# A two-layer hybrid encoder on 8 cores: barriers removed, x streamed, and the next layer's norm placed inside the output projection

## The chip, the cores and the metric

The kernel runs on the 8 cores of one Trainium2 chip. Each core takes one of the 8 sequences of the batch and runs the same program on it; nothing passes between cores. The metric is the device time in microseconds (us) of the slowest core, as the median of several executions. PE is TensorE (matmuls), ACT is ScalarE, DVE is VectorE, POOL is GpSimd, SP is SyncE, which only issues DMAs here. POOL issues the weight DMAs too.

## What is computed

Two layers (DEPTH 2) on x of 2048 tokens by 1024 channels, float32 in and out. Cut to what matters:

```python
def hybrid_layer(x, ...):
    h = rms_norm(x, pre_g)
    z = h @ w_in                       # 1024 -> 4608 columns
    q, k, v, g_a, p_in, g_b, s_u, s_v, g_c = jnp.split(z, offsets, axis=-1)
    o = diff_attention(q, k, v, lam)   # 4 heads, two softmax maps each, chunk-causal (chunks of 64)
    y_a = rms_norm(o, subln_g) * (1.0 - lam_init)
    y_b = multi_scale_pool(p_in, ...)  # trailing means over 2, 4, 8, 16 frames, then a 128x128 map per group
    y_c = spatial_gating(s_u, s_v, ...)# gelu(u) * (W_s LN(gelu(v)) + b) on blocks of 128 positions
    ys = stack(y_a, y_b, y_c) * silu(stack(g_a, g_b, g_c))
    branch = einsum('bsnw,nwd->bsnd', ys, w_branch)
    gates = sigmoid(h @ w_merge + b_merge)
    out = sum(gates * branch) @ w_out
    return x + rms_norm(out, post_g)
```

## The kernel before

A small recorder (`Sched`) turns Python calls into instructions. `op` puts an instruction at the end of its engine's queue in the order of the calls and gives it the waits that its tiles need, so the order of the code is the order of each engine, and an instruction that waits holds back everything behind it on its engine. All activations x stay in SBUF (X, 16 tiles of 128 tokens by 1024). HT holds the normalised, transposed x in bf16. Weights come through a ring of three slots (RING, 1152 KB each at most), loaded by POOL; a slot is loaded again when its block is released.

A layer has these stages, with a barrier after most of them (lines 391, 582, 674, 777, 887), at which ACT, DVE, POOL and SP wait until every engine has finished what was recorded before.

- Norm and V (L338 to L386): four tiles at a time, ACT squares a tile and sums it (L340), takes a square root (L343), DVE inverts it (L348) and scales the tile (L353), PE transposes it (8 transposes, L361), ACT copies it to HT (L364). The V projection (L304) of a group of four follows the next group's norm.
- GA and the first head's QK (L292), 24 jobs of 8 matmuls of 512 columns.
- Attention, head by head (L448 to L580). A step is one block of 256 queries against 128 keys: two score matmuls (L467) and a one-row mask matmul on the diagonal (L472), one Exp of 512 columns (L491), four matmuls into the output banks (L504). Scores run two steps ahead in three banks. When a block of queries is done, DVE normalises it out of its two banks (L511 to L528). The next head's QK jobs are put whole between steps (L529 to L538).
- Pooling: the PIN projection, running sums over 1024 columns on DVE (L643, L650), the map (L608), and the GB gate.
- Spatial gating: SV projection with all statistics (L694, L696) taken before one square root (L733), then a loop over 16 tiles in which ACT and DVE finish tile t+1's layer norm (L744 to L749), PE mixes tile t (L761) and DVE multiplies it in (L765, L768), with GC and SU jobs between.
- For each half of the tokens: the merge stage C, 8 blocks of 2 times 36 matmuls (L801, L818), whose products go over DVE and POOL (L824 to L836), and the output projection, two groups of 8 matmuls per tile (L855), the post norm (L860 to L874) and the residual add (L880).

## Time and profile before

| | us |
|---|---|
| three runs | 1691.64, 1691.96, 1754.77 |
| their median | 1691.96 |
| span of the profiled execution, slowest core | 1688.0 |
| spans of the eight cores | 1680.0 to 1688.0 |
| busy time PE, ACT, DVE, POOL in that span | 1480.2, 762.9, 743.5, 340.5 |

The profile is of one execution on the slowest core; its times count from the first instruction. Busy time of PE is modelled, since matmuls overlap, so the distance from one matmul's start to the next tells more than a matmul's own length. "PEclk" is the clock that PE was granted, as a share of 2.4 GHz. The profiled execution's own device time is not known apart from its span; the median of the three runs is 4.0 above it.

### The profile page before, as it was taken

The page shows a single profiled execution, that of the slowest core. Times are in us where ns is not written, and L with a number is a line of the kernel's source. Part 1 is how long each engine was busy: PE and PEld are TensorE (multiplying, and loading weights), DVE is VectorE, ACT ScalarE, POOL GpSimd, SP SyncE. Part 2 cuts the span into 40 slices and gives each one's busy share as a digit, 9 for nine tenths or more (in the row PEclk, how much of TensorE's full clock was granted, in tenths as well). Part 3 has the DMA queues.
Part 4 walks back from the last instruction along what each step waited for, and adds up shares of the span by engine and source line. Part 5 has one row for each costly group of instructions (what it writes and reads, how often), then busy time and mean ns, then how long its engine had stood idle before and what let it go on. Part 6 is the DMA issues. An engine that isn't in the chain of part 4 may idle for free.

```text
span 1688.0 us, 27635 instructions; the slowest of 8 cores (1680.0 to 1688.0 us)
## 1 busy us (share of the span) xinstructions
PE 1480.2 (88%) x8976; PEld 773.3 (46%) x9120; DVE 743.5 (44%) x1490; ACT 762.9 (45%) x1350; POOL 340.5 (20%) x297
## 2 busy tenths in 40 slices
PE   2898898879987999999828998988799989999997
...
GB/s 242 57 25 14 27 26 2 26 1 1 97 29 29 85 65 70 85 85 62 42 59 14 25 14 26 27 2 26 1 14 84 29 33 80 82 103 137 83 79 100
DMA packets 43355, 88.12 MB, mean 52 GB/s; under 512 B 2256, under 2 KB 33744, under 8 KB 39120
## 3 DMA queue, kind: packets, MB, share of 16 engines
...
q8 instruction: 77, 1.26, 0.3%
q10 hardware_dynamic: 288, 0.66, 0.2%
...
## 4 chain that ended last, share of the span: by engine, by line
PE 76%; DVE 9%; issue 6%; ACT 3%; DMA 3%; POOL 2%; SPq 1%; DVEq 0%; ACTq 0%; POOLq 0%
PE PS L292 20%; PE PS L801 20%; PE PS L818 9%; PE PS L504 9%; PE PS L304 7%; PE PS L467 6%; PE PS L855 3%; POOL X L880 1%; DMA X<-x 1%; ACT JA L340 1%; PE PS L472 1%; PE PS L361 1%; DVE OT L874 1%; DVE VN L747 1%; DVE OUN L518 1%
## 5 line engine op out<-in xcount | busy, mean ns | idle before, releaser
L292 PE MATMUL PS<-HT,RING 128*128 128x512 bf16 x1718 | 396.1, 383 | 26.6 <-DVE QK L434 10.4
L491 ACT ACTIVATE PTB<-PS 128x512 bf16<-128x512 f32 x576 | 297.7, 573 | 127.5 <-PE PS L467 105.5
L801 PE MATMUL PS<-HT,RING 128*128 128x512 bf16 x1508 | 344.6, 383 | 6.6 <-DMA RING<-w_c 2.8
L805 ACT ACTIVATE GT<-PS,VPP 128x512 bf16<-128x512 f32 x192 | 131.5, 687 | 347.8 <-PE PS L801 347.7
L292 PEld LDWEIGHTS PS<-HT,RING 128*128 128x128 bf16 x1792 | 173.7, 99 | 224.1 <-issue 34.0
L504 PE MATMUL PS<-VA,PTB 128*128 128x130 bf16 x2176 | 220.9, 222 | 27.4 <-ACT PTB L491 10.4
L801 PEld LDWEIGHTS PS<-HT,RING 128*128 128x128 bf16 x1536 | 151.3, 99 | 189.6 <-issue 11.9
L467 PE MATMUL PS<-QK 128*128 128x256 bf16 (+1 forms) x1152 | 211.4, 270 | 0.0
L504 PEld LDWEIGHTS PS<-VA,PTB 128*128 128x128 bf16 x2176 | 146.1, 98 | 86.8 <-issue 56.7
L824 DVE TENSOR_TENSOR M<-PS,GT 128x512 f32<-128x512 f32 x64 | 44.3, 691 | 257.2 <-ACT GT L805 227.5
L830 POOL TENSOR_TENSOR M<-M 128x512 f32<-128x512 f32 x64 | 80.6, 1259 | 280.0 <-DVE M L827 262.9
L111 POOL DMA_DIRECT2D RING<-w_in_p x22 | 19.5, 889 | 579.5 <-PE PS L472 332.0
L304 PE MATMUL PS<-RING,HT 128*128 128x512 bf16 x500 | 116.6, 394 | 1.6 <-issue 1.3
L855 PE MATMUL PS<-RING,MG 128*128 128x512 bf16 x500 | 110.2, 379 | 0.6
L361 PE MATMUL PS<-IDENT,XS 128*128 128x128 bf16 x256 | 29.5, 287 | 85.3 <-DVE XS L353 40.3
L467 PEld LDWEIGHTS PS<-QK 128*128 128x128 bf16 x1152 | 92.7, 99 | 10.7
L836 POOL TENSOR_TENSOR MG<-M 128x512 bf16<-128x512 f32 x64 | 80.9, 1264 | 61.1 <-DVE M L833 61.1
L833 DVE TENSOR_TENSOR M<-PS,GT 128x512 f32<-128x512 f32 x64 | 44.3, 692 | 97.8 <-POOL M L830 95.9
L614 POOL TENSOR_TENSOR YB<-YB,TMPB 128x512 bf16<-128x512 bf16 x32 | 46.3, 1467 | 202.3 <-ACT TMPB L611 202.2
L304 PEld LDWEIGHTS PS<-RING,HT 128*128 128x128 bf16 x512 | 52.0, 102 | 64.5 <-issue 9.9
L855 PEld LDWEIGHTS PS<-RING,MG 128*128 128x128 bf16 x512 | 50.0, 98 | 60.5
L431 DVE CAST QK<-PS 64x512 bf16<-64x512 f32 x32 | 21.8, 682 | 108.4 <-PE PS L292 108.4
...
## 6 DMA issues: line engine op xcount, KB each, us to landing
...
X<-x SPq DMA_DIRECT2D x16, 512.0 KB, 14.1
...
```

The costliest lines, as they stand in the source:

```text
L292: ins = pe.matmul(out=bank(b), lhsT=W[:, k, col0:col0 + 128], rhs=HTb(k, tb), start=(k == 0), stop=(k == 7))
L304: ins = pe.matmul(out=PS[:, b, 0:n], lhsT=HT[:, k, t * 128:(t + 1) * 128], rhs=W[:, k, 0:n], start=(k == 0), stop=(k == 7))
L361: ins = pe.transpose(out=PT_[:, k, :], in_=XS[:, b, k * 128:(k + 1) * 128], identity=IDENT[:])
L467: ins = pe.matmul(out=Sb[:, m, c0:256], lhsT=QK[:, hb, 2, kt * 128:(kt + 1) * 128], rhs=QK[:, hb, m, qb * 256 + c0:(qb + 1) * 256], start= ...
L491: S.op("act", lambda: act.activation(out=PTB[:, pb_, :, c0:256], in_=Sb[:, :, c0:256], func=AF.Exp, scale=0.125), reads=[bankreg(sb)], wri ...
L504: ins = pe.matmul(out=Ob[:, a, 0:130], lhsT=PTB[:, pb_, m, j * 128:(j + 1) * 128], rhs=VA[:, kt, h, 0:130], start=(kt == 0 and j == 0), st ...
L801: ins = pe.matmul(out=bank(b), lhsT=W[:, (n * 8 + k) * 128:(n * 8 + k + 1) * 128], rhs=HTb(k, tb), start=(k == 0), stop=(k == 7))
L805: S.op("act", lambda n=n, b=b, gi=gi: act.activation(out=GT[:, gi, n, :], in_=bank(b), func=AF.Sigmoid, bias=pp(l, n * 8 + c)), reads=[ban ...
L818: ins = pe.matmul(out=bank(b), lhsT=W[:, o:o + 128], rhs=Yn[:, k, tb * 512:(tb + 1) * 512], start=(k == 0), stop=(k == 3))
L830: S.op("pool", lambda gi=gi: pool.tensor_tensor(out=M0[:, gi, :], in0=M0[:, gi, :], in1=M1[:, gi, :], op=ALU.add), reads=[f"m1_{gi}"], wri ...
L836: S.op("pool", lambda gi=gi, c=c, tbl=tbl: pool.tensor_tensor(out=MG[:, c, tbl * 512:(tbl + 1) * 512], in0=M0[:, gi, :], in1=M1[:, gi, :], ...
L855: ins = pe.matmul(out=bank(b), lhsT=MG[:, k, tl * 128:(tl + 1) * 128], rhs=Wo[hc][:, k, :], start=(k == 0), stop=(k == 7))
```

## The change

Almost every function is written anew; the host's preparation of the weights and the arithmetic of a layer stay, but for the mask, which is now a bias of the Exp. The parts:

1. No barriers. Tiles that share memory (VA and keys with YC, attention buffers with MG) hand over by the last reads and writes of the tiles concerned (`handover`).
2. x is not kept. Each tile is loaded into one of four buffers (XT) when it is needed; the first layer's result goes to DRAM (x1) and is read again.
3. The inverse square root is two POOL instructions, an add of epsilon and a power of -0.5 (`rsqrt`), in place of a square root on ACT and a reciprocal on DVE.
4. The start (L860 to L883) goes tile by tile: norm, transposes, V of the tile before, one GA job, and a QK job on every second tile.
5. Attention is one stream of 288 steps over four heads, with two score banks. After every step `Fill.give` hands out single matmuls of other jobs, in proportion: the next head's QK, and the pooling (`pool_unit`, now 16 units of 512 columns, with the copy out of PSUM on DVE).
6. Diagonal steps have two Exps (one with the mask as bias) and no mask matmul.
7. Spatial gating goes tile by tile, each tile's layer norm complete within `sv`; SU jobs stand before every four tiles; GB and GC are gates after it.
8. In the output projection of layer 0 each tile's post norm is followed at once by the next layer's norm (`prep`) and, two tiles later, its transposes (`turn`); in the second half V jobs of the next layer are handed out between the matmuls. The post norm's scale by `post_g` is one DVE instruction over two banks, after ACT's Square has read them.

```diff
+        while True:
+            if self.cur is None:
+                if not self.q:
+                    return None
+                self.cur = self.q.pop(0)
+            c = next(self.cur, None)
+            if c is not None:
+                return c
+            self.cur = None
+
+    def give(self, cols):
+        self.acc += cols
+        while self.acc > 0:
+            c = self.step()
+            if c is None:
+                self.acc = 0.0
+                return
+            self.acc -= c
...
+    def rsqrt(acc, out, n, reads, writes, tmp):
+        S.op("pool", lambda: pool.tensor_scalar(out=tmp, in0=acc, scalar1=EPS, scalar2=None, op0=ALU.add),
+             reads=reads, writes=[writes + "_e"])
+        S.op("pool", lambda: pool.tensor_tensor(out=out, in0=tmp, in1=NHALF[:, 0:n], op=ALU.pow),
+             reads=[writes + "_e", "nhalf"], writes=[writes])
```
```diff
-              def a_stats(g):
-                  for t in range(4 * g, 4 * g + 4):
-                      S.op("act", lambda t=t: act.activation(out=JA[:], in_=X[:, t, :], func=AF.Square,
-                                                              accum_out=ST2[:, 16 + t:17 + t]),
-                           reads=[f"x{t}"], writes=["ja", f"ss{t}"])
-                  S.op("act", lambda: act.activation(out=ST2[:, 32 + 4 * g:36 + 4 * g], in_=ST2[:, 16 + 4 * g:20 + 4 * g],
-                                                     func=AF.Sqrt, scale=1.0 / D, bias=EPS),
-                       reads=[f"ss{t}" for t in range(4 * g, 4 * g + 4)], writes=[f"sq{g}"])
-
-              def a_recip(g):
-                  S.op("dve", lambda: dve.reciprocal(out=ST2[:, 48 + 4 * g:52 + 4 * g], in_=ST2[:, 32 + 4 * g:36 + 4 * g]),
-                       reads=[f"sq{g}"], writes=[f"rstd{g}"])
-
...
+    def prep(t, xb):
+
+        S.op("act", lambda: act.activation(out=JA[:], in_=XT[:, xb, :], func=AF.Square, scale=1.0 / 32,
+                                           accum_out=SA[:, 0, t:t + 1]), reads=[f"xt{xb}"], writes=["ja", f"sa{t}"])
+        rsqrt(SA[:, 0, t:t + 1], SA[:, 2, t:t + 1], 1, [f"sa{t}"], f"rstd{t}", SA[:, 1, t:t + 1])
+        S.op("dve", lambda: dve.scalar_tensor_tensor(out=XS[:, t % 2, :], in0=XT[:, xb, :], scalar=SA[:, 2, t:t + 1],
+                                                     in1=GPRE[:], op0=ALU.mult, op1=ALU.mult),
+             reads=[f"xt{xb}", f"rstd{t}", "gpre"], writes=[f"xs{t % 2}"])
```
```diff
+        S.dma("pool", "sw", SW[:], sgu_w_d[l], writes=["sw"])
+        S.dma("sp", "lamv", LAMV[:], lam_d[:, l], writes=["lamv"])
+        S.op("dve", lambda: dve.memset(SW[64:128, :, 0:64], 0.0), writes=["sw"])
...
+        for j in range(2):
+            S.op("dve", lambda j=j: dve.scalar_tensor_tensor(
+                out=JL[:], in0=LAMV[:, 2 * j, :], scalar=1.0, in1=LAMV[:, 2 * j + 1, :], op0=ALU.mult, op1=ALU.mult,
+                accum_out=ST[:, j:j + 1]), reads=["lamv"], writes=["jl", f"st_lam{j}"])
+        S.op("act", lambda: act.activation(out=ST[:, 2:4], in_=ST[:, 0:2], func=AF.Exp),
...
+    for t in range(NT):
+        prep(t, xq[t])
+        if t + NX < NT:
+            xq.append(x_load(0, t + NX))
+        if t == 2:
+            layer_consts(0)
+            S.op("dve", lambda: dve.memset(QP[64:128, :, 0, :], 0.0), writes=["qz"])
+            S.op("dve", lambda: dve.memset(QP[0:64, :, 1, :], 0.0), writes=["qz"])
+        run(turn(t, FILLB))
+        if t >= 1:
+            run(v_job(0, t - 1, MAINB))
+        if t >= 4:
+            tb = t // 4 - 1
+            run(ga_job(0, t % 4, tb, MAINB))
+            if t % 2 == 1:
+                run(qk_job(0, 0, (t % 4) // 2, tb, MAINB))
```
```diff
+        emit_S(0)
+        emit_S(1)
+        left = 0
+        for i in range(len(items)):
+            h = items[i][0]
+            if i % per_head == 0:
+                fill = Fill()
+                for g in fills[h]():
+                    fill.add(g)
+                left = fill_cost(h)
+            emit_exp(i)
+            if i + 2 < len(items):
+                if (i + 2) % per_head == 0:
+                    fill.drain()
+                emit_S(i + 2)
+            emit_AV(i)
+            fill.give(left / (per_head - 4))
+        fill.drain()
...
+    def fill_cost(h):
+        return (4096 * (8 if h < 3 else 0) + 4608 * N_POOL[h] + (2048 if h > 0 else 0))
```
```diff
+        def ev(b):
+            if tb == 0 and u > 0:
+                S.op("pool", lambda: pool.memset(PIN[:, pb, 16:32], 0.0), writes=[f"pin{pb}"])
+            S.op("dve", lambda: dve.tensor_copy(out=PIN[:, pb, 32:544], in_=bank(b)), reads=[psr(b)],
+                 writes=[f"pin{pb}"])
+            if tb < 3:
+                S.op("dve", lambda: dve.tensor_copy(out=PIN[:, 1 - pb, 16:32], in_=PS[:, b, 496:512]),
+                     reads=[psr(b)], writes=[f"pin{1 - pb}"])
+            src, sreg = PIN[:, pb, :], f"pin{pb}"
+            sh, i = 1, 0
+            while sh < w:
+                dst, dreg = WW[:, i % 2, :], f"ww{i % 2}"
+                S.op("dve", lambda src=src, dst=dst, sh=sh: dve.tensor_tensor(
+                    out=dst[:, 16:544], in0=src[:, 16:544], in1=src[:, 16 - sh:544 - sh], op=ALU.add),
+                    reads=[sreg], writes=[dreg])
+                src, sreg = dst, dreg
+                sh *= 2
+                i += 1
+            S.op("dve", lambda src=src: dve.scalar_tensor_tensor(
+                out=PL[:, pb, :], in0=src[:, 32:544], scalar=1.0 / w, in1=PIN[:, pb, 32:544],
+                op0=ALU.mult, op1=ALU.subtract), reads=[sreg, f"pin{pb}"], writes=[f"pl{pb}"])
```
```diff
+            def ev(b):
+                S.op("act", lambda: act.activation(out=GV[:, gb, :], in_=bank(b), func=AF.Gelu), reads=[psr(b)],
+                     writes=[f"gv{gb}"])
+                S.op("dve", lambda: dve.bn_stats(out=BST[:, gb, :], in_=GV[:, gb, :]), reads=[f"gv{gb}"],
+                     writes=[f"bst{gb}"])
+                S.op("dve", lambda: dve.bn_aggr(out=MV[:, gb, :], in_=BST[:, gb, :]), reads=[f"bst{gb}"],
+                     writes=[f"mv{gb}"])
+                rsqrt(MV[:, gb, 1:2], SG[:, 1, t:t + 1], 1, [f"mv{gb}"], f"srstd{t}", SG[:, 0, t:t + 1])
+                S.op("dve", lambda: dve.scalar_tensor_tensor(out=SG[:, 2, t:t + 1], in0=MV[:, gb, 0:1], scalar=-1.0,
+                                                             in1=SG[:, 1, t:t + 1], op0=ALU.mult, op1=ALU.mult),
+                     reads=[f"srstd{t}", f"mv{gb}"], writes=[f"snmr{t}"])
+                S.op("act", lambda: act.activation(out=VN[:, nb, :], in_=GV[:, gb, :], func=AF.Identity,
+                                                   scale=SG[:, 1, t:t + 1], bias=SG[:, 2, t:t + 1]),
+                     reads=[f"gv{gb}", f"srstd{t}", f"snmr{t}"], writes=[f"vn{nb}"])
+                S.op("dve", lambda: dve.tensor_tensor(out=VN[:, nb, :], in0=VN[:, nb, :], in1=LNG[:, 0, :],
+                                                      op=ALU.mult), reads=["lng"], writes=[f"vn{nb}"])
+                S.op("dve", lambda: dve.tensor_tensor(out=VNB[:, t % 3, :], in0=VN[:, nb, :], in1=LNG[:, 1, :],
+                                                      op=ALU.add), reads=[f"vn{nb}", "lng"], writes=[f"vnb{t % 3}"])
+            run(proj_tm(l, "SV", t, ev, ALLB))
...
+        for tb in range(4):
+            for c in range(4):
+                su(c, tb)
+            for t in range(4 * tb, 4 * tb + 4):
+                sv(t)
+                if te and t in (1, 2):
+                    run(te.pop(0))
+                if t >= 2:
+                    mix(t - 2)
```
```diff
+    def wo_post(l, t, b, xb):
+        O2 = PS[:, b:b + 2, :]
+        ob = t % 2
+        S.op("act", lambda: act.activation(out=JA[:].rearrange("p (b n) -> p b n", b=2), in_=O2, func=AF.Square,
+                                           scale=1.0 / 32, accum_out=SP_[:, 0, t:t + 1]),
+             reads=[psr(b), psr(b + 1)], writes=["ja", f"pss{t}"])
+        S.op("dve", lambda: dve.tensor_tensor(out=OG[:, ob, :].rearrange("p (b n) -> p b n", b=2), in0=O2,
+                                              in1=GPOST[:].rearrange("p (b n) -> p b n", b=2), op=ALU.mult),
+             reads=[psr(b), psr(b + 1), "gpost"], writes=[f"og{ob}"])
+        rsqrt(SP_[:, 0, t:t + 1], SP_[:, 2, t:t + 1], 1, [f"pss{t}"], f"prstd{t}", SP_[:, 1, t:t + 1])
+        S.op("dve", lambda: dve.scalar_tensor_tensor(out=XT[:, xb, :], in0=OG[:, ob, :], scalar=SP_[:, 2, t:t + 1],
+                                                     in1=XT[:, xb, :], op0=ALU.mult, op1=ALU.add),
+             reads=[f"og{ob}", f"prstd{t}"], writes=[f"xt{xb}"])
...
+        for tl in range(8):
+            t = hf * 8 + tl
+            b = PAIRB.next()
+            gen = wo_mm(l, tl, hf, b)
+            for c in gen:
+                if fill is not None and tl >= 2:
+                    fill.give(per_tile * c / 8192)
+            if tl + 2 < 8:
+                xbs[tl + 2] = x_load(l, hf * 8 + tl + 2)
+            wo_post(l, t, b, xbs[tl])
+            if not last:
+                if tl >= 2:
+                    run(turn(t - 2, FILLB))
+                prep(t, xbs[tl])
...
+        S.handover(YC_R + ["lng"], VA_R + ["va_ones"] + KT_R)
+        layer_consts(n)
+        fill = Fill()
+        for t in range(8):
+            fill.add(v_job(n, t, FILLB))
+        wo_phase(l, 1, fill, 8 * 4096 / 6)
+        fill.drain()
+        run(turn(14, FILLB))
```

Where the order changes, at three places. The first is DVE at the program's start, before the loop's fourth tile: XS is the scaled tile, SW the spatial weights, JL and ST the lambda sums, QK or QP the zeroed halves of the queries, U the V projection's result. Before:

```order
L319 SCALAR_TENSOR_TENSOR JL,ST<-LAMV 128x64
L322 SCALAR_TENSOR_TENSOR JL,ST<-LAMV 128x64
L327 TENSOR_TENSOR ST<-ST 128x1
L329 TENSOR_SCALAR ST<-ST 128x1
L332 MEMSET QK 64x2x2048
L333 MEMSET QK 64x2x2048
L336 MEMSET VA 128x64x2
L348 RECIPROCAL ST<-ST 128x4
L353 SCALAR_TENSOR_TENSOR XS<-X,ST,GREP 128x1024 x4
```

and now:

```order
L394 SCALAR_TENSOR_TENSOR XS<-XT,SA,GPRE 128x1024
L459 MEMSET SW 64x4x64
L460 TENSOR_SCALAR ST<-VPP 128x1
L462 TENSOR_TENSOR ST<-VPP 128x4
L466 SCALAR_TENSOR_TENSOR JL,ST<-LAMV 128x64 x2
L471 TENSOR_TENSOR ST<-ST 128x1
L473 TENSOR_SCALAR ST<-ST 128x1
L866 MEMSET QP 64x2x2048
L867 MEMSET QP 64x2x2048
L411 CAST U<-PS 128x4x128
L394 SCALAR_TENSOR_TENSOR XS<-XT,SA,GPRE 128x1024
```

The constants and the two long memsets stood ahead of the first tile and now stand between the third and the fourth; the memset of SW, which needs SW's DMA, was in the spatial gating stage and now stands there too.

The second is DVE late in the first head of the attention: RS and the rows behind it take a block of queries out of its banks, L610 to L631 are one pooling unit, L646 takes the pooling map out. Before, a block of queries and a QK job only:

```order
L431 CAST QK<-PS 64x512
L434 CAST QK<-PS 64x512
L511 RECIPROCAL RS<-PS 128x4
L513 TENSOR_SCALAR RS<-RS,ST 128x2
L518 TENSOR_SCALAR OUN<-PS,RS 128x128
L521 SCALAR_TENSOR_TENSOR OUN<-PS,RS,OUN 128x128
L525 SCALAR_TENSOR_TENSOR JO,ST<-OUN 128x128
```

and now:

```order
L545 SCALAR_TENSOR_TENSOR JL,SO<-U 128x128 x2
L610 COPY U<-PS 128x512
L613 COPY U<-PS 128x16
L619 TENSOR_TENSOR U<-U 128x528 x4
L625 SCALAR_TENSOR_TENSOR U<-U 128x512
L629 TENSOR_TENSOR T<-U,RCNT 128x16
L631 TENSOR_TENSOR U<-T,U 128x16
L610 COPY U<-PS 128x512
L613 COPY U<-PS 128x16
L619 TENSOR_TENSOR U<-U 128x528 x4
L625 SCALAR_TENSOR_TENSOR U<-U 128x512
L646 TENSOR_SCALAR YB<-PS,VPP,ST 128x512
```

Two whole pooling units stand in DVE's queue ahead of the first map's result and of the next block of queries.

The third is DVE in the spatial gating loop, one tile: LNG are the norm's constants, GV and YC (now U) the mixed tile. Before:

```order
L747 TENSOR_TENSOR VN<-VN,LNG 128x512
L749 TENSOR_TENSOR VNB<-VN,LNG 128x512
L765 TENSOR_TENSOR GV<-PS,LNG 128x512
L768 TENSOR_TENSOR YC<-YC,GV 128x4x128
L747 TENSOR_TENSOR VN<-VN,LNG 128x512
```

and now:

```order
L695 BN_STATS BST<-U 128x6
L697 BN_AGGR MV<-BST 128x2
L700 SCALAR_TENSOR_TENSOR SG<-MV,SG 128x1
L706 TENSOR_TENSOR U<-U 128x512
L708 TENSOR_TENSOR U<-U 128x512
L719 TENSOR_TENSOR U<-PS,U 128x512
L722 TENSOR_TENSOR U<-U 128x4x128
```

A tile's statistics came from an earlier pass and now stand in the loop, with POOL's power between L697 and L700 and ACT's scaling between L700 and L706.

## Rows read from the trace of the kernel before

**Rows 1.** Busy time by stage: us, PE, PEld, DVE, ACT, POOL, PEclk, DMA, GB/s

```profile
0.00:128.00 128.00, 86.11 (x437) 43.23 (x446) 46.84 (x58) 48.56 (x72) 7.46 (x14) 0.96 0.48 107
128.00:363.00 235.00, 199.74 (x1968) 136.40 (x1987) 118.17 (x372) 159.90 (x300) 3.49 (x4) 0.97 0.11 17
363.00:526.00 163.00, 149.21 (x704) 68.37 (x716) 99.30 (x132) 77.64 (x123) 49.10 (x37) 0.96 0.21 36
526.00:654.00 128.00, 125.48 (x566) 56.97 (x577) 35.19 (x53) 34.52 (x50) 42.12 (x37) 0.97 0.39 69
654.00:683.00 29.00, 28.84 (x134) 13.11 (x135) 15.69 (x33) 11.71 (x35) 10.66 (x9) 1.00 0.23 42
683.00:810.00 127.00, 124.04 (x566) 56.39 (x577) 37.10 (x58) 35.76 (x55) 46.01 (x42) 1.00 0.48 83
810.00:967.00 157.00, 111.64 (x559) 54.94 (x567) 65.47 (x98) 61.78 (x113) 17.89 (x17) 0.83 0.21 33
...
1650.00:1688.00 38.00, 27.14 (x125) 12.11 (x124) 19.46 (x41) 13.43 (x41) 12.50 (x10) 0.89 0.28 111
```

**Rows 2.** The chain that ended last, stage C: start, us, engine, tile, line

```profile
585.16 5.18 PE PS L801 x24
```

**Rows 3.** Timeline in attention: start, us, engine, line, operation

```profile
203.79 2.69 ACT L491 ACTIVATE PTB<-PS 128x512 bf16<-128x512 f32 x5 [2.99 <-PE PS L467]
...
206.60 0.38 PE L467 MATMUL PS<-QK 128*128 128x256 bf16 x2
...
207.05 0.38 PE L467 MATMUL PS<-QK 128*128 128x256 bf16 x2
```

**Rows 4.** Timeline of DVE: a QK job's casts, a block of queries, two running sums

```profile
204.54 0.68 DVE L431 CAST QK<-PS 64x512 bf16<-64x512 f32 x1
...
206.04 0.18 DVE L511 RECIPROCAL RS<-PS 128x4 f32<-128x4 f32 x1
...
206.67 0.35 DVE L518 TENSOR_SCALAR OUN<-PS,RS 128x128 f32<-128x128 f32 x1
...
207.80 0.35 DVE L518 TENSOR_SCALAR OUN<-PS,RS 128x128 f32<-128x128 f32 x1
...
375.69 1.24 DVE L643 TENSOR_TENSOR WA<-PIN 128x1040 f32<-128x1040 f32 x1
377.03 1.24 DVE L643 TENSOR_TENSOR WB<-WA 128x1040 f32<-128x1040 f32 x1
```

**Rows 5.** Timeline of ACT and DVE in the spatial gating stage

```profile
430.45 0.69 DVE L694 BATCH_NORM_STATS2 BST<-GV 128x6 f32<-128x512 bf16 x1 [1.60 <-ACT GV L692]
431.25 0.18 DVE L696 BATCH_NORM_AGGREGATE MV<-BST 128x2 f32<-128x6 f32 x1
...
467.66 0.81 ACT L744 ACTIVATE VN<-GV,ST 128x512 f32<-128x512 bf16 x1 [0.73 <-DVE ST L737]
468.57 0.69 DVE L747 TENSOR_TENSOR VN<-VN,LNG 128x512 f32<-128x512 f32 x1 [1.01 <-ACT VN L744]
469.44 0.69 DVE L749 TENSOR_TENSOR VNB<-VN,LNG 128x512 bf16<-128x512 f32 x1 [0.17 <-DVE VN L747]
...
472.55 0.68 DVE L765 TENSOR_TENSOR GV<-PS,LNG 128x512 bf16<-128x512 f32 x1
```

**Rows 6.** Groups of instructions, norm: count, busy us, mean ns, idle before

```profile
L353 DVE SCALAR_TENSOR_TENSOR XS<-X,ST,GREP 128x1024 bf16<-128x1024 f32 x32 | 39.4, 1280 | 3.1 <-PE PS L361 2.6 <-DVE ST L348 0.5
L340 ACT ACTIVATE JA<-X 128x1024 bf16<-128x1024 f32 x32 | 33.8, 1056 | 7.9 <-DMA X<-x 5.3 <-ACT JA L340 0.4
```

**Rows 7.** Groups of instructions on POOL

```profile
L830 POOL TENSOR_TENSOR M<-M 128x512 f32<-128x512 f32 x64 | 80.6, 1259 | 280.0 <-DVE M L827 262.9 <-PE PS L818 17.1
L137 POOL MEMSET const-float32-0.0<- 128x1 f32 x1 | 0.1, 98 | 0.5 <-issue 0.5
```

**Rows 8.** DMA issues: count, size, median us to landing

```profile
SW<-sgu_wT POOLq DMA_DIRECT2D x2, 128.0 KB, 14.1
```

**Rows 9.** Timeline of DVE at the start: the two memsets

```profile
13.04 3.47 DVE L332 MEMSET QK<- 64x4096 bf16 x1 [0.91 <-issue]
...
17.42 3.47 DVE L333 MEMSET QK<- 64x4096 bf16 x1 [0.91 <-issue]
```

**Rows 10.** Busy time in the second layer's norm, columns as in rows 1

```profile
868.00:880.00 12.00, 6.07 (x48) 4.65 (x48) 8.97 (x10) 9.78 (x17) 0.00 (x0) 0.50 0.00 1
880.00:891.00 11.00, 9.70 (x47) 4.92 (x48) 2.51 (x4) 8.04 (x13) 0.00 (x0) 0.80 0.00 1
```

1252 lines of the change are left out of this document (557 added, 695 removed).

## The prediction

> **What bounds the kernel now.** I read the busy time by stage first, because the change rewrites every stage. PE is busy 199.74 of 235 us in the first attention, 149.21 of 163 from pooling to spatial gating, 125.48 of 128 in the merge stage and 111.64 of 157 in the stretch that holds layer 0's second output projection and layer 1's norm [rows 1]. The granted clock there is 0.83; in its middle it falls to 0.50, which is the 1.2 GHz level, while PE works 6.07 of 12 us, and climbs again once PE works 9.70 of 11 [rows 10]. Then the chain that ended last: in the merge stage it is matmuls alone, 24 in 5.18, so 0.2158 us per matmul of 512 columns [rows 2]. I use that for every full matmul. Last the timelines, for what one loop pass costs on DVE and ACT. So PE bounds most stages, and what can go is its idle time: some 42 us at the start, 45 around layer 1's norm, 14 twice around spatial gating, and part of 35 twice in attention.
>
> **The change part by part.** The sum is made in span of the profiled execution, 1688.0; the median of the runs is 4.0 above it, which I add at the end.
>
> One unknown is in four places: R, the time of the two POOL instructions on one element per partition, with the hand-off between them. The trace shows no power. The smallest POOL row is a memset of one element, 98 ns, the nearest arithmetic one takes 1259 ns for 512 elements [rows 7]. So R lies between 2 x 0.1 + 0.1 = 0.3 and 2 x 1.26 + 0.1 = 2.6 us. I take 0.7, nearer the memset, since the width is the memset's. A hop between engines I put at 0.1: from ACT's VN (467.66 + 0.81 = 468.47) to DVE's multiply at 468.57 [rows 5].
>
> *Start, 128 to 172.* Tiles 0 to 2 are quick and the third is scaled at about 21. Then DVE stands before the memset of SW, whose DMA is issued behind the ring loads and takes 14.1 to land [rows 8]: about 35. Lambda's small operations and their Exp add some 3, the two memsets 17.42 + 3.47 - 13.04 = 7.9 [rows 9]. Tile 4 begins near 48. From there ACT's queue holds one tile's Silu ahead of the next tile's square, and nothing is a tile ahead, so a pass is a sum: square 1.06 [rows 6], R 0.7, scaling 1.28 [rows 6], four hops, transposes and copy 1.2 (8 quarter matmuls 0.43, the copy a little under VN's 0.81 [rows 5]), V and GA 16 x 0.2158 = 3.45, Silu 0.6 (an Exp of as many columns takes 0.54 [rows 3]): 8.7; I add 0.5 since PE would idle half of it, and a gap of that kind shows 0.50 of the clock [rows 10]. 12 x 9.2 = 110. Eight QK jobs of 8 matmuls, 8 x 1.73 = 14, end at 172; these are the jobs of the 128 us before.
>
> *Attention with pooling, 235 to 228, twice.* The pooling projection moves in here from the next stage. Before, ACT's Exps set a step (five in 2.69, 0.54 each), while one step's scores can start 0.445 us after the last one's (207.05 - 206.60) [rows 3], which I take as PE's own part of a step: 256 full ones make 114, 32 half ones 7, together 121. Handed out between them are 192 QK and 128 pooling matmuls, 320 x 0.2158 = 69, and 6 of maps and transposes: PE needs 196. The fills stretch a step to 0.73, which hides the Exp and half of the second Exp of a diagonal step. DVE is late next: a block of queries took 207.80 - 206.04 = 1.76 with one tile, of it 207.80 - 206.67 = 1.13 the tile, so 2.9 with two; now the two tiles' steps alternate, and I take 2.5; a running sum over 1040 costs 1.34 [rows 4], so over 528 about 0.81 with fixed cost, and a unit of group 3 is a copy 0.8, 0.15, four sums 3.2 and the difference 0.8: 5.0. The sum on DVE is 32 x 2.5 = 80, QK casts 25 (12 pairs of 206.04 - 204.54 = 1.5, 12 keys of 0.7), three heads' norms and transposed outputs 15 (12 x 1.28 [rows 6]), pooling 74: 194, as much as PE. Late in heads 0 to 2 a unit comes every 4.9 us and a block every 6.6, 1.4 times what DVE can take, and PE waits for the two pairs of output banks to come free: 4.5 us in head 0, 7 to 9 in the others, where the transposes wait for DVE too. PE's own part is 50 in each of heads 0 to 2 and 45 in head 3, where DVE, with seven units, needs 53. With 2.5 to start: 57 + 59 + 59 + 53 = 228.
>
> *Spatial gating and gates, 163 to 152, twice.* Per tile DVE holds in one queue the statistics, a wait for POOL, a wait for ACT, the two multiplies and the mix: statistics 431.25 - 430.45 + 0.18 = 0.98 after the gelu, R 0.7, a small op 0.2, VN 0.91, scale 0.87, add 0.7, mix 0.7 and out 0.35 [rows 5], with hops 5.8. PE has 8 matmuls (1.7) beside it and waits. 16 x 5.8 = 93, plus 9 to fill, plus 50 for some 29 gate jobs x 1.73: 152.
>
> *Merge stage, 4 x 125.* 576 matmuls x 0.2158 = 124.3 and a gap, against 128 and 127 [rows 1].
>
> *Output projection, layer 0.* First half 29 to 53: per tile DVE goes round scaling by post_g, residual, ACT's square, POOL, scaling of the next norm: 3 x 1.28 [rows 6] + 1.2 + R and hops 1.0 = 6.0, and R once more is under PE. PE needs 16 x 0.2158 = 3.5. 8 x 6.0 + 5 = 53. Second half with layer 1's norm, V, GA and QK, 157 to 120: a DMA of the spatial weights again stands ahead on DVE (24 us until the first tile is scaled), then 6 + 6 x 6.9 = 47 (6.0 and a V job's copy) and 28 jobs x 1.73 = 48: 120. Layer 1: 28.5 and 34.5, from 29 and 38, since the norm is absent there and one scaling less is on the tail.
>
> *Barriers and streamed x.* A barrier gone is counted in the stages. Loads of x stand on SP two tiles ahead of their use, 12 us in a loop of 6.0 a tile, behind the store of a finished tile; DMA is busy 0.11 to 0.48 of a stage [rows 1], so I cost load, store and second load at nothing. If that cover failed, each of 16 tiles would wait about as long as a weight's 14.1 [rows 8] less the 12, some 30 in all. On POOL, the weight loads stand ahead of the powers, in attention behind the release of a block that PE has just left; nothing stands between them in gating.
>
> Sum: 172 + 228 + 152 + 125 + 53 + 125 + 120 + 228 + 152 + 125 + 28.5 + 125.5 + 34.5 = 1668.5, so 1672. About 84 us won (layer 1's norm 37, two attentions 14, two gatings 22, merges 7, ends 4) are given back at the start (44) and in the first output projection (24).
>
> The Trainium skill, "GPSIMD Engine Reference", section "Performance versus the Vector engine", states 4497 ns for an add of 2048 elements in float32. A straight line through that and the 1259 ns of [rows 7] meets one element at about 0.18 us: an estimate by which R would be 0.5 and the sum 13 us lower. The same page, "Engine selection", tells to keep elementwise work off this engine, which speaks against the change; no run here shows a power on it.
>
> **The rivals.**
>
> *A, PE keeps running in attention (faster).* If the matmuls handed out one at a time cover DVE's lateness, each attention takes its 196 plus 3: 2 x 29 less, 1614. For it: only DVE, not PE, has a burst, and my 7 to 9 us per head rest on costs of DVE that I took at their widest. Against: the queue is in order, with two units ahead of a block of queries, and only two pairs of output banks.
>
> *B, POOL's power costs like its wide arithmetic (slower).* With R = 2.6 instead of 0.7, the loops where R stands alone in the pass (16 at the start, 32 in gating, 16 in layer 0's output projection) each lose 1.9: 64 x 1.9 = 122, so 1794. It passes 2% slower, 1725.8, from R = 0.7 + 54 / 64 = 1.55. For it: the 1259 ns [rows 7]. Against: 98 ns for one element.
>
> *C, the waiting start loop leaves PE at 1.2 GHz.* PE works under half of a pass of 9.2, and a gap with half work shows a granted 0.50 [rows 10]. Twice 0.2158 on 16 matmuls of 12 tiles adds less than 41; with what waits anyway, 28: 1700.
>
> **How the numbers follow.** Forecast 0.44, A 0.34, B 0.16, C 0.06. The forecast's own range is 1640 to 1705, from R at 0.4 to 1.2 (19 lower, 32 higher) and 10 on the DVE costs. Two per cent, about what a measurement of this kernel can tell from no change, is 1658.1 and 1725.8. A is faster entirely; of the forecast a tenth lies below 1658 and a tenth above 1726: faster 0.34 + 0.04 = 0.38, slower 0.16 + 0.04 = 0.20, the same 0.42. The range reaches past A, since other loops could also be shorter than summed, and over halfway to B: 1595 to 1750.
>
> **What would show it.** Right: DVE's scaling at L394 with its fourth instance at 46 to 48 and the next ones 9 apart; the gating stage's tile 5.8 apart; in attention PE idle 4 to 9 us near each head's end behind reads of output banks; the POOL rows of L348 and L350 at 0.2 to 0.4 each. Wrong: a POOL power over 0.8 (B), attention under 210 (A), or a start under 150, which would say that the waits of a pass overlap after all.

## The result, and the profile after

The changed kernel takes 1789.55 us (median) against 1691.8: 1.058 times as long, 95% interval 1.056 to 1.060. The forecast was 1672, and the range ended at 1750. The experiments' times are medians too, but executions of one kernel can lie up to 12% apart, and where they did (wo_ahead, te_late, pool_mixed, sv_ahead, late_pairs, mixed_late_pairs, all_edits) the lowest time stands, beside the stages of its profile.

By stage, the changed kernel's profile (us from the start, then busy time of PE, PEld, DVE, ACT and POOL, PEclk, DMA share, GB/s; the stages answer to [rows 1], with pooling now inside attention):

```profile
0.00:192.70 192.70, 105.28 (x440) 48.08 (x448) 46.98 (x55) 45.14 (x67) 19.48 (x45) 0.89 0.32 72
192.70:442.50 249.80, 209.76 (x2009) 157.40 (x2049) 162.51 (x466) 173.41 (x353) 14.81 (x16) 0.95 0.13 18
442.50:599.60 157.10, 129.14 (x582) 57.88 (x593) 62.16 (x128) 49.94 (x81) 53.74 (x68) 0.90 0.24 44
599.60:723.90 124.30, 123.67 (x565) 56.33 (x576) 32.41 (x47) 34.76 (x50) 44.23 (x40) 1.00 0.49 75
723.90:777.00 53.10, 33.78 (x181) 15.84 (x182) 28.76 (x24) 22.37 (x36) 22.20 (x33) 0.91 0.54 141
777.00:907.50 130.50, 125.23 (x572) 57.48 (x585) 33.92 (x49) 36.07 (x52) 44.17 (x41) 0.97 0.60 97
907.50:1065.30 157.80, 113.12 (x505) 49.75 (x513) 49.93 (x62) 37.87 (x59) 23.05 (x42) 0.86 0.36 75
1065.30:1319.60 254.30, 211.86 (x2010) 158.97 (x2048) 164.47 (x471) 173.14 (x353) 14.80 (x16) 0.95 0.10 15
1319.60:1476.80 157.20, 130.62 (x582) 57.88 (x594) 61.11 (x123) 50.06 (x81) 53.72 (x68) 0.87 0.22 43
...
1753.90:1788.40 34.50, 27.49 (x126) 12.35 (x126) 20.77 (x17) 8.92 (x16) 8.85 (x18) 0.94 0.58 199
```

The start took 128 and takes 192.7. Attention, pooling and gating took 235 + 163 = 398 in layer 0 and take 406.9. Layer 0's first merge stage gains 4 and its second loses 3.5, the first output projection goes from 29 to 53.1, and the stretch with layer 1's norm, where I saw 37 us to win, stays: 157 before, 157.8 now. PE's busy time over the span is nearly the same (1480.2 and 1485.0), so what is lost is waiting, and a granted clock below 1.00 in every stage that waits.

The groups of POOL's inverse square root (count, busy us, mean ns, idle before), which [rows 7] could only bound:

```profile
L350 POOL TENSOR_TENSOR SO<-SO,NHALF 128x16 f32<-128x16 f32 x8 | 23.5, 2938 | 1.2
...
L350 POOL TENSOR_TENSOR SA<-SA,NHALF 128x1 f32<-128x1 f32 x32 | 18.2, 568 | 4.8 <-POOL SA L348 0.2
...
L348 POOL TENSOR_SCALAR SA<-SA 128x1 f32<-128x1 f32 x32 | 7.1, 223 | 204.8 <-ACT JA L391 204.8
```

A power on one column takes 0.57 and the add before it 0.22; with 0.15 between them R, the prediction's name for the two together, is 0.94. The power over 16 columns, once per head, takes 2.94: I had priced no such power.

One pass of the start loop, timeline, PE's weight loads left out (start, us, engine, line, operation; in brackets the idle time before and what ended it):

```profile
107.81 1.05 ACT L391 ACTIVATE JA<-XT 128x1024 bf16<-128x1024 f32 x1
108.75 0.19 ACT L391 ACTIVATION_READ_ACCUMULATOR JA<-XT 128x1 f32 x1
109.10 0.22 POOL L348 TENSOR_SCALAR SA<-SA 128x1 f32<-128x1 f32 x1 [9.23 <-ACT JA L391]
109.47 0.57 POOL L350 TENSOR_TENSOR SA<-SA,NHALF 128x1 f32<-128x1 f32 x1
110.21 1.28 DVE L394 SCALAR_TENSOR_TENSOR XS<-XT,SA,GPRE 128x1024 bf16<-128x1024 f32 x1 [3.93 <-POOL SA L350]
111.64 0.89 PE L402 MATMUL PS<-IDENT,XS 128*128 128x128 bf16 x8 [4.43 <-DVE XS L394]
...
112.75 2.90 PE L368 MATMUL PS<-RING,HT 128*128 128x512 bf16 x7 [0.22 <-issue]
115.49 3.62 PE L357 MATMUL PS<-HT,RING 128*128 128x512 bf16 x16
...
117.48 0.60 ACT L418 ACTIVATE YA<-PS 128x512 bf16<-128x512 f32 x1 [3.84 <-PE PS L357]
117.97 1.05 ACT L391 ACTIVATE JA<-XT 128x1024 bf16<-128x1024 f32 x1
```

Everything stands in one line: square, power, scaling, transposes, V (the row shows 7 of its 8 matmuls), GA with a QK job behind it, Silu, next square, 117.97 - 107.81 = 10.16 us from one to the next, and PE idles 4.43 of it.

What PE waited for in the first attention, and in layer 0's second output projection (us in total, times, longest):

```profile
PE PS L588 <- DVE U L428: 6.9, 2, 3.9
PE PS L588 <- DVE U L613: 5.6, 1, 5.6
...
PE PS L518 <- DVE U L540: 1.4, 1, 1.4
```

```profile
PE PS L368 <- DVE U L411: 19.0, 4, 6.5
PE PS L402 <- DVE U L411: 13.2, 3, 10.7
PE PS L368 <- DMA RING<-w_in_p: 8.3, 1, 8.3
```

In attention the output banks, which I had named, cost 1.4 us (L518 behind L540). The transposes of the last head's output (L588) cost 12.5: they wait for a fill bank whose copy on DVE stands behind the scaling L578, which waits for POOL's 2.94 (three times, 11.0 us in all). In the output projection PE's queue stops at V jobs and transposes until DVE has made the copy of the V job before (L411), which stands behind the next norm. That norm's scaling on DVE, for tile 8 and for tile 15:

```profile
933.31 1.28 DVE L394 SCALAR_TENSOR_TENSOR XS<-XT,SA,GPRE 128x1024 bf16<-128x1024 f32 x1 [2.51 <-POOL SA L350]
...
1008.70 1.28 DVE L394 SCALAR_TENSOR_TENSOR XS<-XT,SA,GPRE 128x1024 bf16<-128x1024 f32 x1 [2.85 <-POOL SA L350]
```

Seven passes take 1008.70 - 933.31 = 75.4, 10.8 each on average, from 6.4 to 15.2.

### The profile page after: what moved, and what is told of

Same layout as the page of the kernel before. It is cut to its first block, busy times and chain, and to the rows that moved or that the text cites. A ratio compares the mean times of both kernels' runs of the same rounds, so it can differ in the third digit from the quotient of the medians.

```text
span 1788.4 us, 27496 instructions; the slowest of 8 cores (1774.7 to 1788.4 us)
## 1 busy us (share of the span) xinstructions
PE 1485.0 (83%) x8819; PEld 797.1 (45%) x8992; DVE 748.3 (42%) x1549; ACT 708.4 (40%) x1262; POOL 397.1 (22%) x483
## 4 chain that ended last, share of the span: by engine, by line
PE 63%; DVE 15%; issue 9%; ACT 4%; POOL 4%; DMA 3%; DVEq 1%; POOLq 0%; ACTq 0%
PE PS L773 18%; PE PS L357 17%; PE PS L783 9%; PE PS L493 6%; PE PS L518 5%; PE PS L803 4%; PE PS L368 3%; DMA SW<-sgu_wT 1%; ACT U L703 1%; DVE BST L695 1%; DVE U L706 1%; DVE U L619 1%; DVE XS L394 1%; DVE XT L817 1%; ACT JA L391 1%
## 5 line engine op out<-in xcount | busy, mean ns | idle before, releaser
L510 ACT ACTIVATE U<-PS 128x512 bf16<-128x512 f32 (+1 forms) x576 | 314.7, 549 | 113.3 <-PE PS L493 92.1
L788 DVE TENSOR_TENSOR U<-PS,U 128x512 f32<-128x512 f32 x192 | 132.6, 692 | 464.5 <-ACT U L777 216.8
L777 ACT ACTIVATE U<-PS,VPP 128x512 bf16<-128x512 f32 x192 | 131.8, 687 | 350.9 <-PE PS L773 345.9
L493 PE MATMUL PS<-QP,U 128*128 128x256 bf16 (+1 forms) x1152 | 219.5, 273 | 17.9 <-ACT U L510 8.2
L518 PE MATMUL PS<-U 128*128 128x130 bf16 x2176 | 224.0, 225 | 3.5 <-DVE U L540 2.8
L518 PEld LDWEIGHTS PS<-U 128*128 128x128 bf16 x2176 | 172.4, 100 | 20.6 <-issue 5.8
L493 PEld LDWEIGHTS PS<-QP,U 128*128 128x128 bf16 x1152 | 106.1, 100 | 97.8 <-issue 38.3
L792 POOL TENSOR_TENSOR U<-U 128x512 f32<-128x512 f32 x64 | 80.8, 1263 | 266.2 <-DVE U L788 266.2
L803 PE MATMUL PS<-RING,U 128*128 128x512 bf16 x501 | 128.5, 394 | 0.5
L795 POOL TENSOR_TENSOR U<-U 128x512 bf16<-128x512 f32 x64 | 81.0, 1265 | 60.8 <-DVE U L788 60.8
L394 DVE SCALAR_TENSOR_TENSOR XS<-XT,SA,GPRE 128x1024 bf16<-128x1024 f32 x32 | 41.1, 1283 | 83.5 <-POOL SA L350 80.5
```

Of the source, the lines that this page charges most:

```text
L493: calls = [(lambda m=m: pe.matmul(out=Sb[:, m, c0:256], lhsT=KT[:, hb, kt * 128:(kt + 1) * 128], rhs=QP[:, hb, m, qb * 256 + c0:(qb + 1) * ...
L510: S.op("act", lambda: act.activation(out=PTB[:, b, :, lo:256], in_=Sb[:, :, lo:256], func=AF.Exp, scale=0.125), reads=[psr(i % 2)], writes ...
L518: calls = [(lambda m=m, j=j: pe.matmul(out=Ob[:, m * 2 + j, 0:130], lhsT=PTB[:, b, m, j * 128:(j + 1) * 128], rhs=VA[:, kt, h, 0:130], sta ...
L777: S.op("act", lambda n=n, b=b: act.activation(out=GT[:, gi, n, :], in_=bank(b), func=AF.Sigmoid, bias=pp(l, n * 8 + c)), reads=[psr(b), "v ...
L788: S.op("dve", lambda n=n, b=b, M_=M_: dve.tensor_tensor(out=M_[:, gi, :], in0=bank(b), in1=GT[:, gi, n, :], op=ALU.mult), reads=[psr(b), f ...
L792: S.op("pool", lambda: pool.tensor_tensor(out=M0[:, gi, :], in0=M0[:, gi, :], in1=M1[:, gi, :], op=ALU.add), reads=[f"m1_{gi}"], writes=[f ...
```

## The experiments

My theory after the result, called Q in the texts below: each loop is written as one chain through in-order queues with nothing a tile ahead, so a pass is a sum, whatever each piece costs. The rivals are P, that POOL's price is a cost by itself, and K, that the clock is a cause.

### The start loop: start_ahead

```diff
+    prep(0, xq[0])
     for t in range(NT):
-        prep(t, xq[t])
+        if t + 1 < NT:
+            prep(t + 1, xq[t + 1])
```

> One edit: in the start loop the norm of tile t+1 is issued before the transposes, V and GA of tile t. Theory Q (each loop is one chain through in-order queues with nothing a tile ahead, so its pass is a sum): a pass falls from 10.3 us to what PE needs, about 5, so the start ends near 125 to 135 instead of 192.7 and the time falls by 55 to 68 us, to 1722 to 1735. Theory P (the price of POOL's power is what slowed the kernel): the power still runs 16 times in the loop, at most 15 us are won. Theory K (a low granted clock is the cause and not the consequence): V jobs in the loop still take 2.9 us for 8 matmuls.

Measured: 1723.2, 66.4 less. A stretch of the loop in its profile, and of the changed kernel's (columns as above):

```profile
60.00:110.00 50.00, 49.51 (x295) 24.99 (x294) 24.55 (x28) 28.41 (x43) 7.92 (x20) 1.00 0.22 67
```

```profile
60.00:180.00 120.00, 76.64 (x319) 34.92 (x324) 27.95 (x31) 31.33 (x47) 8.70 (x22) 0.83 0.14 43
```

PE is busy all the time and its clock is 1.00: the granted clock of 0.83 followed from the waits. From V's first matmul to GA's first it is 1.72 us (80.41 to 82.13), where the changed kernel takes 2.74 (112.75 to 115.49). The start ends at 126.5. Theory Q met its numbers; P (15 at most) and K did not.

### The constants: consts_late

```diff
 def layer_consts(l):
-        S.op("dve", lambda: dve.memset(SW[64:128, :, 0:64], 0.0), writes=["sw"])
...
 def sgu_phase(l):
+        S.op("dve", lambda: dve.memset(SW[64:128, :, 0:64], 0.0), writes=["sw"])
```

> One edit: the memset of SW, on which DVE waits for SW's DMA, stands in the spatial gating stage and not among the constants. Theory Q: DVE's 11.6 us in the start go wholly; of its 14.4 us in layer 0's second output projection only what PE does not lose to the wait for the V weights (to 923) anyway, 3 to 10. Together 14 to 22 us less, 1768 to 1776. Rival: DVE's wait is hidden, since x is still being loaded and PE waits for weights: under 5 us less.

Measured: 1782.8, 6.7 less. The wait was real in the changed kernel (first row below); taken away, another took its place in this one (second row): lambda's vector, which SP issues at 32.05, behind a load of x that waits for a free buffer.

```profile
39.14 0.27 DVE L459 MEMSET SW<- 64x256 bf16 x1 [11.60 <-DMA SW<-sgu_wT]
```

```profile
39.11 0.23 DVE L465 SCALAR_TENSOR_TENSOR JL<-LAMV 128x64 f32<-128x64 f32 x1 [7.38 <-DMA LAMV<-lam_rep]
```

DVE gets on at the same time in both, and the start is no shorter than in runs that leave it alone (190.0; 190.4 to 192.9 in wo_ahead, v_after and te_late). In layer 1 DVE's wait of 14.4 for the same DMA goes, and the first scaling comes at 916.56 instead of 933.31; but PE waits for V's weights until 922.5 (923.1 in the changed kernel), so that stretch gains only some 3. The whole is between the two expectations, and neither had lambda.

### The price of POOL: no_power and ahead_no_power

```diff
 def rsqrt(acc, out, n, reads, writes, tmp):
-        S.op("pool", lambda: pool.tensor_scalar(out=tmp, in0=acc, scalar1=EPS, scalar2=None, op0=ALU.add),
-             reads=reads, writes=[writes + "_e"])
-        S.op("pool", lambda: pool.tensor_tensor(out=out, in0=tmp, in1=NHALF[:, 0:n], op=ALU.pow),
-             reads=[writes + "_e", "nhalf"], writes=[writes])
+        S.op("dve", lambda: dve.tensor_scalar(out=out, in0=acc, scalar1=EPS, scalar2=1.0, op0=ALU.add,
+                                              op1=ALU.mult), reads=reads, writes=[writes])
```

> The two POOL instructions of the inverse square root are one DVE instruction, an add of epsilon; the power of -0.5 is left out, so the time has the dependencies but not the power. Theory Q: R falls from 0.94 to about 0.3; 0.64 us on 12 passes of the start, 32 of gating and 16 of layer 0's output projection are 38, and six waits of 3.4 us in attention 15 to 20: 45 to 65 less, 1725 to 1745, still slower than before. Theory P (my rival B): nearly all of the 98 us lost come back, under 1700.

Measured: 1711.2, 78.4 less: more than Q's 45 to 65, not the 98 of P. The first gating stage gives 15.6 of it (141.5 for 157.1): there DVE's wait of 1.27 per tile gives way to one instruction of 0.15, and a pass falls from 5.95 to some 5.1, by more than the 0.64 that Q counted. Layer 1's norm gives 13.0, the first attention 9.9, the start 9.5. So POOL's price, worth 78 us where it is bare, is most of what separates the changed kernel from the one before. Whether it must be paid is the question of the second run, the same edit in the kernel all_but_spread (below), whose loops are a tile ahead:

> all_but_spread with the POOL instructions of the inverse square root replaced as in no_power (the power of -0.5 is left out). Theory Q: a price is paid only where nothing runs beside it, so what was worth 78 us in the changed kernel is worth under 20 here: 1550 to 1568. Theory P: POOL's power is a cost of its own: 50 to 78 less, 1490 to 1520.

Measured: 1575.8, not less but 7.6 more than all_but_spread. The stages up to the first output projection, of all_but_spread and then of ahead_no_power (whose second row holds attention and gating together):

```profile
0.00:109.40 109.40, 80.22 (x440) 39.86 (x449) 46.09 (x54) 44.49 (x67) 20.23 (x45) 1.00 0.55 125
109.40:344.00 234.60, 208.54 (x2011) 156.10 (x2051) 163.21 (x467) 173.19 (x353) 14.78 (x16) 0.97 0.13 20
344.00:482.20 138.20, 121.63 (x581) 55.01 (x590) 62.00 (x129) 51.95 (x81) 53.18 (x68) 0.95 0.24 50
...
606.50:646.90 40.40, 32.28 (x190) 16.80 (x192) 30.16 (x26) 24.14 (x39) 23.86 (x37) 0.94 0.71 210
```

```profile
0.00:107.40 107.40, 79.76 (x448) 39.48 (x448) 48.55 (x70) 44.60 (x67) 6.60 (x13) 1.00 0.57 128
107.40:482.30 374.90, 332.55 (x2641) 211.80 (x2641) 227.69 (x614) 224.69 (x434) 42.31 (x44) 0.97 0.19 30
...
606.60:646.90 40.30, 33.04 (x194) 17.08 (x193) 31.69 (x42) 24.34 (x39) 4.13 (x5) 0.90 0.83 215
```

POOL's busy time falls from 20.23 to 6.60 at the start, and both kernels reach 646.90 at the same microsecond. P falls: the price counted because it stood in the chain. The time lies 8 above Q's range, though, and what the run compares is POOL's two instructions with an add on DVE: up to there DVE waits 33 us for POOL's powers in all_but_spread (29.2 at L394, 4.1 at a head's output) and 17 for ACT's sums in ahead_no_power. That a power costs nothing wherever it stands is not shown. Why the second kernel is 7.6 longer stays open.

### The output projection: v_after, wo_ahead, ahead_v_between

v_after takes the V jobs out of the loop; `fill.drain()`, which stands behind it, issues them:

```diff
-        wo_phase(l, 1, fill, 8 * 4096 / 6)
+        wo_phase(l, 1, None, 0)
```

wo_ahead leaves them and moves the norm:

```diff
             wo_post(l, t, b, xbs[tl])
             if not last:
-                if tl >= 2:
-                    run(turn(t - 2, FILLB))
-                prep(t, xbs[tl])
+                if tl >= 3:
+                    run(turn(t - 3, FILLB))
+                if tl >= 1:
+                    prep(t - 1, xbs[tl - 1])
+        if not last:
+            run(turn(hf * 8 + 5, FILLB))
+            prep(hf * 8 + 7, xbs[7])
```

> One edit: the V jobs of the next layer's first eight tiles stand behind layer 0's second output projection and not between its matmuls. Theory Q (PE's queue holds the output projection behind a V job whose bank waits for a DVE copy that stands behind the next tile's norm): passes fall from 10.8 to about 6.5, 8 x 4.3 = 34 less, and 14 of V jobs stand bare: 15 to 25 less, 1765 to 1775. Rival (the spread V jobs fill PE's idle time): 10 to 14 more, 1800 to 1804.

> One edit: in layer 0's output projection the norm of tile t-1 (and its transposes, one tile later) is issued behind tile t's post norm, not tile t's own norm. Theory Q: DVE no longer waits for ACT's square and POOL's power of the tile it has just finished, so a pass of 6.5 us falls towards the 4.0 that DVE and PE need: first half 59 to 42 to 46, second half 10 to 20 less; 25 to 35 in all, 1755 to 1765. Rival (the loop is bound by DVE's and ACT's own work): under 8 less.

Measured: v_after 1774.0, 15.5 less, as Q had it; its seven passes are 6.4 to 6.8, none 10 to 15. wo_ahead 1751.2, 38 less, a little beyond Q's 25 to 35; its two halves:

```profile
721.40:762.80 41.40, 33.07 (x194) 17.09 (x193) 30.19 (x26) 24.45 (x39) 24.04 (x37) 0.90 0.70 199
888.10:1029.80 141.70, 112.30 (x513) 49.65 (x511) 50.17 (x62) 37.37 (x59) 26.28 (x42) 0.89 0.38 84
```

In the first half the norm a tile behind takes out 12, and the merge stage that follows gains 5, since it no longer waits for the last transposes; the second half goes from 157.8 to 141.7. The spread V jobs, with everything else ahead:

> all_but_spread without the edit of v_after: the V jobs stand between the output projection's matmuls again. Theory Q: with the norm a tile behind, DVE's copy of a V job no longer waits for a power, and the spread jobs fill PE's idle time: equal or up to 8 less, 1560 to 1570. Rival (the wait for V's weights and the two fill banks cost whatever the norm does): 8 to 18 more, 1576 to 1586.

Measured: 1597.3, 29 more than all_but_spread, beyond the rival's 8 to 18. The stretch of layer 1's norm in all_but_spread and in this kernel, and what PE waited for in the latter:

```profile
773.70:882.70 109.00, 102.04 (x503) 47.52 (x512) 50.24 (x61) 37.77 (x59) 31.23 (x42) 0.98 0.50 109
773.90:913.20 139.30, 111.73 (x514) 49.68 (x513) 51.02 (x61) 37.37 (x59) 26.48 (x42) 0.90 0.37 85
```

```profile
PE PS L368 <- DVE U L411: 11.8, 3, 4.9
PE PS L368 <- DMA RING<-w_in_p: 8.9, 1, 8.9
```

The stretch alone is 30 longer; PE waits 11.8 us in it for copies of V jobs (L411) and 8.9 for V's weights, at a granted clock of 0.90 instead of 0.98. Filling PE's queue with matmuls that need something late fills it with waits: here my theory was wrong and its rival too mild.

### Attention: te_late, pool_mixed, spread, late_pairs, mixed_late_pairs

In te_late the power stays at the head's start, and the scaling L578 becomes `te_scale`, which `later` calls:

```diff
                 out.append(j)
-                if i in (1, 2) and te:
+                if i == 1 and te:
+                    out.append(later())
+                if i in (3, 4) and te:
                     out.append(te.pop(0))
```

> One edit in attention: the scaling of the last head's output on DVE, which waits for POOL's power over 16 columns (2.94 us), is issued after two QK jobs of the next head, and the transposes two jobs later; the power itself starts where it did. Theory Q: three times per attention DVE's 3.4 us wait goes, with PE's wait behind it (3 to 6 each) and the low clock after it: 20 to 40 less in both layers, 1750 to 1770. Rival (PE is covered by the four output banks there): under 6 less.

Measured: 1749.9, 39.7 less, at the upper end of Q. Its first attention:

```profile
192.80:425.50 232.70, 208.82 (x2050) 155.33 (x2050) 162.79 (x466) 173.51 (x353) 14.80 (x16) 0.98 0.16 20
```

17 less than 249.80, with the clock at 0.98 instead of 0.95. The next four tested what my prediction said of pooling. pool_mixed puts a head's three units between its QK jobs, the first at position 3 and two QK jobs between the next:

```diff
-                jobs.append(pool_unit(l, u0 + k, FILLB))
+                pj = [pool_unit(l, u0 + k, FILLB)]
...
+                if h < 3:
+                    jobs[at:at] = pj
+                    at += len(pj) + 2
```

> One edit in attention: in heads 0 to 2 the three pooling units stand between the QK jobs instead of all behind them; the work is the same. My prediction's step (DVE falls behind late in each head, since a unit of 5.0 comes every 4.9 us and a block of queries every 6.6): 4 to 6 us less in each of six heads, 20 to 36 in all, 1753 to 1770. Rival (DVE's sum over the head counts, not its order): within 6 us.

Measured: 1835.3, 46 more. Both expectations are wrong. spread adds a list from which a unit's sums are issued one per step:

> The edit of pool_mixed, and beside it: a pooling unit's copies out of its bank are issued at once, its sums and difference one per attention step, so that the copy or cast of the next bank never stands behind a whole unit on DVE. Theory B2 (there are two fill banks; PE's queue stops when the job after next finds its bank's copy behind 5 us of sums; that is what pool_mixed made worse and what also costs late in each head of the changed kernel): not only pool_mixed's 46 come back, an attention takes 225 to 238 instead of 249: 1745 to 1775. Rival (DVE's sum, or the number of switches between streams, counts): still over 1800.

Measured: 1842.2 (1838.1 at the lowest). B2 falls, and its rival, over 1800, came: no better than pool_mixed. What PE waited for in the first attention of spread:

```profile
PE PS L659 <- DVE U L637: 16.5, 5, 5.5
PE PS L357 <- DVE QP L433: 15.9, 6, 3.1
PE PS L493 <- DVE QP L433: 7.2, 3, 2.8
```

Three waits that the changed kernel does not have, or hardly (3.1 once at a map): the pooling map (L659) for its own unit's last step, jobs for the bank of a query job, and a head's first scores (L493) for the last casts. Two more runs reverse the order of the query blocks, in the changed kernel and in pool_mixed:

```diff
-    QORDER = [7, 0, 6, 1, 5, 2, 4, 3]
+    QORDER = [3, 4, 2, 5, 1, 6, 0, 7]
```

> One edit in the changed kernel: the order of the query blocks in a head is reversed (3, 4, 2, 5, 1, 6, 0, 7), so the short blocks, behind which DVE has two blocks to take out within a few steps, come late and beside the pooling units, not early and beside the QK jobs. Theory H1 (pool_mixed lost since pooling and pairs of blocks fall together on DVE): 15 to 45 more, 1805 to 1835. Theory H2 (pool_mixed lost since the last QK jobs then end a head, and the next head's first scores wait for their casts): within 8 of 1790.

> pool_mixed and late_pairs together: pooling in the middle of a head, pairs of blocks late. H1: the two are apart again, so pool_mixed's loss of 46 shrinks to under 20: under 1810. H2: the next head's first block (3) still waits for the last casts: 1825 to 1845.

Measured: late_pairs 1794.5 at the lowest, mixed_late_pairs 1839.2. H1 falls twice, and both times lie where H2 had them. But the wait that H2 names is 7.2 us, in a first attention that spread makes 25.5 longer, and in mixed_late_pairs it is not there, so what H2 names is a part at most; the waits for query casts (16.7) and for the units' last step (13.8) are. So the order QK first, pooling behind is better by 46, the waits that the other order brings are shown, and why it brings the two large ones stays open.

### Spatial gating: sv_ahead, sv_su

`sv` ends behind the power, and what stood behind it is `sv_b`; the last two lines are of sv_su alone, which has no block of SU jobs but the first:

```diff
                 sv(t)
+                if t >= 1:
+                    sv_b(t - 1)
+                if tb < 3:
+                    su(t % 4, tb + 1)
```

> One edit in spatial gating: tile t's gelu, statistics and power are issued before the scaling of tile t-1. Theory Q: a pass is no longer the sum of DVE, POOL and ACT; from 5.6 per tile with its SU job to 4.0 to 4.5: 16 x 1.1 to 1.6 = 18 to 25 per layer, 36 to 50 in all, 1740 to 1753. Rival (DVE's own 3.6 us per tile with its gaps already bound it): under 10 less.

> The edit of sv_ahead, and the four SU jobs that stood as a block before every four tiles are handed out one per tile. In sv_ahead the pass was 4.6 instead of 5.95, but DVE waited 6.4 us at each block of SU jobs. If that is where its gain went, four tiles take 18.4 instead of 23.8: 18 to 24 less per layer, 1742 to 1755. If DVE has another limit, no more than sv_ahead's 11 less: about 1778.

Measured: sv_ahead 1778.7, 10.9 less, a miss; sv_su 1755.75, 34 less, just past the upper end of its 1742 to 1755. What DVE waited for in the loop, in the changed kernel, in sv_ahead and in sv_su:

```profile
DVE SG L700 <- POOL SG L350: 19.4, 15, 1.6
DVE U L706 <- ACT U L703: 15.2, 15, 1.0
```

```profile
DVE BST L695 <- ACT U L693: 15.6, 3, 6.4
DVE U L712 <- ACT U L709: 15.2, 15, 1.0
```

```profile
DVE U L712 <- ACT U L709: 15.2, 15, 1.0
```

sv_ahead took the wait for POOL, with passes of 4.6 for 5.95, and got three waits of 5 us on average at the blocks of SU jobs, which a slower DVE had hidden; with those handed out too the passes of 4.6 stay and the gain is there.

### Together: all_but_spread, all_edits

> The edits of start_ahead, consts_late (with lambda's load and the two memsets at the top as well), wo_ahead, v_after, te_late and sv_su together. If the parts are independent: 66 + 12 + 38 + 5 + 39 + 40 = 200 less, 1580 to 1605, which beats the kernel before by 5%. If POOL's price were the bound, they would overlap and stay near 1700.

> The edits of all_but_spread and spread. If spread wins 10 to 20 per attention: 1545 to 1585. If te_late has taken the same stalls already: equal to all_but_spread within 10.

Measured: all_but_spread 1568.2, 0.925 of the kernel before (0.918 to 0.933) and 221 less than the changed kernel. The six edits alone give 66 + 7 + 38 + 15 + 40 + 34 = 200; together more, and 12 beyond the range, with the start at 1.00 and gating at 0.95 of the clock. Part of that is work that no single run moved: lambda's load and the two long memsets stand at the top here, and the start ends at 109.4, not at start_ahead's 126.5. all_edits is 1655.2, 87 more: spread costs nearly twice the 49 to 53 that it costs alone, with the same three waits in its trace (20.0, 15.7 and 7.0). Neither expectation came. A likely reason, which no run tests, is in spread's trace: PE's waits at the transposes of the last head's output are 1.4 there and 12.5 in the changed kernel, so alone it won back what te_late wins too.

## Why the prediction was wrong

**What held.** The mechanism: a pass of each rewritten loop is a sum along in-order queues. The gating pass is 5.95 (5.8 said), a pass of the first output projection 6.5 (6.0) and that stage 53.1 (53; so close by luck, since eight passes of 6.5 leave 1 of the 5 that I had added), three of the merge stages 124.3 to 124.9 (125), layer 1's ends 27.9 and 34.5 (28.5, 34.5). Streaming x, which I put at nothing, shows as 7.1 us of DVE's waits for reloaded tiles, all in layer 1.

**What failed**, in span, 1788.4 for 1668.5. Four terms were too low, 117 of the 120 together; the second merge stage (130.5 for 125, behind the last transposes) and small gains make the rest:

- Layer 1's norm with V, GA and QK: 157.8 for 120. The step was "6 + 6 x 6.9", 47 for seven passes: they take 75.4, 10.8 on average, which is 28 of the 38. What follows the last scaling takes 56.6 for 48, with 3.2 of waiting for weights. I charged the V job's copy to DVE's sum and left out that PE, too, is one queue: the output projection stands behind the V job, the V job behind its bank, the bank behind the copy, the copy behind the next norm. v_after and wo_ahead show it.
- Attention: 249.8 and 254.3 for 228. The stalls are there, but not the output banks: 1.4 us of PE's waits, where I had 4 to 9 per head. I priced POOL's power for one column and not te_norm's for 16, 2.94 us, with PE behind it; te_late got back 17 and 20. That its 232.7 is near my 228 is luck: 30 of the 228 were waits for DVE, most of them at the output banks. The other part of the stalls, pooling late in a head, I had as a thing of order; pool_mixed shows that this order was the better one.
- The start: 192.7 for 172. R is 0.94 for 0.7, ACT's read of the sum is 0.19 that I had left out, and V's eight matmuls take 2.74 at the low clock for 1.73, where I gave the clock 0.5 per pass. That is 1.0 per pass, 12 of the 21. The fourth scaling comes at 50.27, said for 46 to 48; the rest, which lies before and behind the even passes, is not taken apart.
- Gating: 157.1 and 157.2 for 152. Half is the pass, 0.15 longer with R, 2.4 in 16; and two instructions of the last head's output (L591, 1.28 each) stand in the loop, which I had counted nowhere.

**The rivals.** B gave 1794 and the time is 1789.55, but not by B's mechanism: its R was 2.6, and R is 0.94. That the two numbers meet is luck. Its threshold, R at 1.55 for over 2% slower, is wrong with it, since my forecast had the four terms above too low. Half of B is right: with POOL's part taken out the kernel is 78 faster. A had no support: attention is nowhere near 199. C's low clock is seen in part, 0.83 over the loop and not 0.50, and as a follower of the waits.

My estimate from a figure of the Trainium skill, "GPSIMD Engine Reference", section "Performance versus the Vector engine", was 0.18 us for one element of an add; the add takes 0.22 here, which is near, and the power, which the estimate did not cover, 0.57. The same page's section "Engine selection" sends elementwise adds and multiplies on a tile to VectorE. An add on one column takes DVE 0.15 us in no_power and POOL 0.22, so the trace agrees as to which is quicker; what an inverse square root would take on DVE no run shows, since no_power leaves out the power, and in ahead_no_power the move gains nothing.
